# PEER experts: each gather brings four choices of 32 tokens instead of one choice of 128

### What does this kernel compute?

```python
def block(xb):                       # 128 tokens
    ...
    sc, pos = lax.top_k(cand, PEER_TOPK)
    eid = jnp.take_along_axis(cid, pos, axis=-1)
    g = jax.nn.softmax(sc, axis=-1)
    act = jax.nn.gelu(jnp.einsum('thed,td->the', u_tab[eid], xb), approximate=False)
    return jnp.einsum('the,thed->td', (g * act), v_tab[eid])
```

### What does the change do?

A gather now brings four choices of 32 tokens: partition 32k+i of slot j holds choice 4m+k of token 32(j%4)+i. PE multiplies the eight slots' rows with a 128x32 block matrix, and the result goes to the 32 output partitions of strip j%4. For the dots, `h` of a pass is copied into `hrep`, four times 128 partitions, by matmuls with slices of the identity ("copies"), and the picked ids and gates are reordered in the same way ("pickc"). `h` shrinks from four tiles to two, `gmod` from two rows to one, ids and gates to two passes; closing a pass works in place in `expert_sum` and hands it on two operations later.

```diff
 def rows8(q, half, first, last):                      # PE
     for j in range(RING):
         pe.wait_ge(diag_ready, q * RING + j + 1)
+        lo = SW * (j % STRIPS)
         for c in range(2):
-            mm = pe.matmul(expert_sum[:, c * 512:(c + 1) * 512], diag[:, j % NDIAG, :],
+            mm = pe.matmul(expert_sum[lo:lo + SW, c * 512:(c + 1) * 512], diag[:, j, :],
                            ring[:, j, D + c * 512:D + (c + 1) * 512],
-                           start=(first and j == 0), stop=(last and j == RING - 1))
+                           start=(first and j < STRIPS), stop=(last and j >= RING - STRIPS), skip_group_check=True)
         mm.then_inc(slots_free, 1)
...
+def copies(st):                                       # PE, before each pass
+    p = st[2]
+    for j in range(STRIPS):
+        for c in range(2):
+            n = J[st] + 2 * j + c
+            open_bank(n)
+            for k in range(STRIPS):
+                mm = pe.matmul(bank(n)[SW * k:SW * (k + 1), :], ident[:, SW * j:SW * (j + 1)], h[:, p % 2, c * 512:(c + 1) * 512],
+                               start=True, stop=True, skip_group_check=True)
+            mm.then_inc(bank_full[n % NB], 1)
+
+def pickc(st):                                        # PE, twice a pass
+    n = J[st]
+    open_bank(n)
+    pe.wait_ge(eg_ready, 2 * st[2] + part(st) + 1)
+    for j in range(STRIPS):
+        for k in range(STRIPS):
+            mm = pe.matmul(bank(n)[SW * k:SW * (k + 1), 32 * j:32 * j + 32].rearrange("p (e m) -> p e m", e=2), ident[:, SW * j:SW * (j + 1)],
+                           eg[:, :, :].rearrange("p e (m k) -> p e m k", k=STRIPS)[:, :, :, k], start=True, stop=True, skip_group_check=True)
+    mm.then_inc(bank_full[n % NB], 1)
...
-act.activation(diag[:, (j + k) % NDIAG, :], ident, ACT.Copy, scale=wexp[:, b + k:b + k + 1]).then_inc(diag_ready, 1)
+act.activation(diag[:, j + k, :], block_id, ACT.Copy, scale=wexp[:, b + k:b + k + 1]).then_inc(diag_ready, 1)
...
+def copies(st):                                       # ACT
+    for j in range(STRIPS):
+        for c in range(2):
+            copy_out(J[st] + 2 * j + c, hrep[:, j, c * 512:(c + 1) * 512], bank(J[st] + 2 * j + c)[:, :])
...
-def post_norm(tiles, s, y):                           # DVE
+def post_norm(tiles, y, taken):
     after = turns(tiles)
     for t in tiles:
-        after(dve.tensor_tensor(h[:, t, :], y if y is not None else h[:, t, :], gmod[:, s, :], ALU.mult))
-        if y is not None:
-            dve.sem_inc(sum_taken, 1)
+        after(dve.tensor_tensor(y(t), y(t), gmod[:, :], ALU.mult))
     for t in tiles:
-        after(dve.scalar_tensor_tensor(out=x[:, t, :], in0=x[:, t, :], scalar=ALPHA, in1=h[:, t, :], op0=ALU.mult, op1=ALU.add))
+        after(dve.scalar_tensor_tensor(out=x[:, t, :], in0=x[:, t, :], scalar=ALPHA, in1=y(t), op0=ALU.mult, op1=ALU.add))
     chains_end()
+    if taken:
+        dve.sem_inc(sum_taken, 1)
...
+def pickc(st):                                        # DVE
...
+    job_done(dve, n)
+    for k, dst in enumerate((eid, gates)):
+        ins = dve.tensor_copy(dst[:, lo:lo + E // 2].rearrange("p (m j) -> p m j", j=STRIPS),
+                              bank(n)[:, 0:E].rearrange("p (j e m) -> p e m j", j=STRIPS, e=2)[:, k])
...
 dve.wait_ge(row_in[j], (q + 1) * 16)
 r = ring[:, j, 0:D]
+if first and j < STRIPS:
+    job_drained(dve, first[0] + 2 * j + 1)
-dve.tensor_tensor_reduce(out=r, in0=r, in1=h[:, t, :], scale=1.0, scalar=0.0, op0=ALU.mult,
+dve.tensor_tensor_reduce(out=r, in0=r, in1=hrep[:, j % STRIPS, :], scale=1.0, scalar=0.0, op0=ALU.mult,
                          op1=ALU.add, accum_out=dots[:, b:b + 1]).then_inc(dots_ready, 1)
```

More of the change, by code:

```diff
@@ L42 @@
 PH, NK, TOPK = 8, 128, 16
+STRIPS = 4
+SW = P // STRIPS
 E = PH * TOPK
@@ L48 @@
 GROUP = 1
-NDIAG = RING
 NW = 3
@@ L54 @@
 LOWEST = -3.0e38
-C_ID, C_COS, C_SIN, C_IOTA, C_SUM, C_ONE, C_END = 0, 128, 256, 384, 400, 402, 403
+C_ID, C_COS, C_SIN, C_IOTA, C_BLK, C_ONE, C_END = 0, 128, 256, 384, 400, 432, 433
 Q_VB, Q_GB, Q_CB, Q_LG, Q_LB, Q_CW, Q_MQ, Q_MK, Q_END = 0, 4, 8, 12, 16, 20, 144, 148, 152
@@ L105, in picks, with copies @@
     def picks(t):
-        return [(f"pick{x}{half}", t // 4, t) for half in range(2) for x in "ab"]
-    walk = mod_pairs(0, (0, 1)) + [("norm", 0, 0)] + mod_pairs(0, (2, 3)) + [("msum", 0, 3)] + mixer0(0) + picks(0)[:2] + [("begin", 0, 0)]
+        return [(f"pick{x}{half}", t // 4, t) for half in range(2) for x in "abc"]
+    def copies(p):
+        return ("copies", p // 4, p)
+    walk = mod_pairs(0, (0, 1)) + [("norm", 0, 0)] + mod_pairs(0, (2, 3)) + [("msum", 0, 3)] + mixer0(0) + [copies(0)] + picks(0)[:3] + [("begin", 0, 0)]
     q = 0
@@ L127, in first_experts @@
     def first_experts(l, s, t):
-        for st in parts("r", 8, l, s)[4:] + picks(t)[2:] + picks(t + 1):
-            if st[0][:5] != "pickb":
+        for st in parts("r", 8, l, s)[4:] + picks(t)[3:] + picks(t + 1):
+            if st[0][:5] not in ("pickb", "pickc"):
                 experts(1)
@@ L135, in order @@
     experts(1)
-    spread(mixer0(1) + picks(2)[:2], 2 * GPT - 10)
-    experts(2)
+    spread(mixer0(1) + picks(2)[:3], 2 * GPT - 11)
+    experts(3)
     first_experts(0, 1, 2)
@@ L146, in order @@
     walk += [("heads", 1, 1)] + parts("merge", 4, 1, 1) + [("post", 1, 1), ("ln2", 1, 1)] + parts("r", 8, 1, 1)[:4]
-    walk += picks(4)[:2] + [("begin", 1, 0)]
+    walk += [copies(4)] + picks(4)[:3] + [("begin", 1, 0)]
     first_experts(1, 1, 4)
@@ L161, in order @@
             if stop % GPT == 0:
+                if stop // GPT not in (4, 6):
+                    out.append(copies(stop // GPT))
                 out.append(("close", stop // GPT - 1, 0))
@@ L191, in sooner @@
     for i in range(1, len(out) - 1):
-        if out[i][0] == "close" and out[i - 1][0] == "experts" and kind(out[i + 1][0]) in UNIT_STAGES + ("sc", "conv", "mod", "msum", "picka", "pickb"):
+        if out[i][0] == "close" and out[i - 1][0] in ("experts", "copies") and kind(out[i + 1][0]) in UNIT_STAGES + ("sc", "conv", "mod", "msum", "picka", "pickb"):
             out[i], out[i + 1] = out[i + 1], out[i]
@@ L206, in plan @@
         k = kind(name)
-        count = {"mod": 1, "msum": 1, "ln1": 4, "ln2": 4, "kv": 2, "rope": 3, "chan": 4, "mg": 1, "r": 4, "sc": 4, "gatesum": 1, "turnsum": 1, "score": 2,
+        count = {"mod": 1, "msum": 1, "copies": 8, "pickc": 1, "ln1": 4, "ln2": 4, "kv": 2, "rope": 3, "chan": 4, "mg": 1, "r": 4, "sc": 4, "gatesum": 1, "turnsum": 1, "score": 2,
                  "head": 4, "heads": 4}.get(k, 2 if k in UNIT_STAGES else 0)
@@ L241, in build @@
     PLAIN = UNIT_STAGES + ("mod", "msum", "kv", "mg")
-    SCALAR_WALK, VECTOR_WALK = sooner(WALK, PLAIN + ("sc",)), sooner(WALK, PLAIN + ("sc", "r"))
+    SCALAR_WALK, VECTOR_WALK = sooner(WALK, PLAIN + ("sc",)), sooner(WALK, PLAIN + ("sc", "r", "pickc"))
     first, second = (VECTOR_WALK.index(("close", p, 0)) for p in range(2))
@@ L258, in build @@
         x = sb("x", [P, TILES, D])
-        h = sb("h", [P, TILES, D])
+        h = sb("h", [P, NS, D])
+        hrep = sb("hrep", [P, STRIPS, D])
         ht = sb("ht", [P, KD, ST])
         rows = sb("rows", [P, 2, D])
-        gmod = sb("gmod", [P, 2, D])
+        gmod = sb("gmod", [P, D])
         lngb = sb("lngb", [P, 2, D])
@@ L273, in build @@
         rstd = sb("rstd", [P, 20])
-        gates = sb("gates", [P, TILES * E])
-        eid = sb("eid", [P, TILES * E], U32)
+        gates = sb("gates", [P, 2 * E])
+        eid = sb("eid", [P, 2 * E], U32)
         rows_idx = sb("rows_idx", [P, 2, RING], U32)
@@ L279, in build @@
         wexp = sb("wexp", [P, 2 * RING])
-        diag = sb("diag", [P, NDIAG, P])
+        diag = sb("diag", [P, RING, SW])
         small = sb("small", [P, 32])
@@ L341, in build @@
         left = cut(256)
+        eg = cut(E).rearrange("p (k n) -> p k n", k=2)
         assert at <= AREA - 1408
@@ L359, in build, with normed, column_of @@
         mparts = (ring_all[:, 10 * D:11 * D].rearrange("p (k n) -> p k n", k=2), arena[:, AREA - 1408:AREA - 384].rearrange("p (k n) -> p k n", k=2))
-        og = h[:, 0:2, :]
-        hh = h[:, 2:4, :]
+        og = hrep[:, 0:2, :]
+        hh = hrep[:, 2:4, :]
+        spare = {(0, 1): arena[:, 0:D], (1, 0): arena[:, AREA - 1408:AREA - 384]}
+        def normed(st, i):
+            return spare[st[1:]] if i and st[0] == "ln1" and st[1:] in spare else h[:, i, :]
+        def column_of(q):
+            return (q // GPT % 2) * E + q % GPT * RING
+        block_id = con[:, C_BLK:C_BLK + SW]
         bank_full = [sem(f"bank_full{i}") for i in range(NB)]
@@ L385, in build @@
         scexp_ready = sem("scexp_ready")
+        eg_ready = sem("eg_ready")
         eid_ready = sem("eid_ready")
@@ L482, in mod @@
                         unit(a["w_mod"][1], i * UW)
+                    sp.wait_ge(lngb_used, 4)
+                    mod_row(0, 1, 5, gmod[:, :], "gmod")
                     sp.wait_ge(eid_ready, 8)
@@ L540, in chan @@
```

(106 more changed lines are left out.)

6 lines of the change are left out of this document (2 added, 4 removed).

### What did one profiled run look like?

One profiled execution on the slowest core, in us unless ns is written; L12 is line 12 of the kernel. 1 busy time (PEld: TensorE's weight loads), 2 busy tenths in 40 slices (PEclk: granted clock), 3 DMA queues, 4 the chain that ended last, 5 costly groups with the idle time before them and its releaser, 6 DMA issues. The chain is left out here.

```text
span 2923.2 us, 26029 instructions
## 1 busy us (share of the span) xinstructions
PE 2223.6 (76%) x6928; PEld 1165.8 (40%) x6928; DVE 1660.8 (57%) x4003; ACT 901.3 (31%) x2699; POOL 984.0 (34%) x772
## 2 busy tenths in 40 slices
PE   5756595898678697877877868968865967778886
PEld 3535352463325362442222324546653622222222
DVE  1654569646685666677444454444445695455555
ACT  1120133434433333333333333322201333333333
POOL 0000233332243334334443434410002335656664
PEclk8777797998889899988998979979987989999999
DMA  6353597997689898989999989952335979999997
GB/s 240 136 202 127 235 426 302 366 404 301 276 325 378 350 398 357 392 340 389 427 427 393 427 349 426 423 212 86 115 122 209 405 300 394 427 398 427 427 428 333
DMA packets 137169, 957.32 MB, mean 327 GB/s; under 512 B 17096, under 2 KB 17608, under 8 KB 23248
## 3 DMA queue, kind: packets, MB, share of 16 engines
q0 software_dynamic: 110592, 805.36, 66.6%
q1 hardware_dynamic: 26464, 150.61, 13.7%
HBM read 954.76 MB, written 1.15 MB: 327 GB/s over the span
## 5 line engine op out<-in xcount | busy, mean ns | idle before, releaser
L775 PE MATMUL expert_sum<-ring,diag 128*128 128x512 f32 x3072 | 1479.3, 628 | 459.1 <-ACT diag L966 457.7
L622 POOL DMA_INDIRECT ring<-in_uv,rows_idx x768 | 983.8, 1281 | 1910.4 <-PE expert_sum L775 783.8
L1364 DVE CUSTOM_DVE_ANT_0 ring<-ring,h 128x1024 f32<-128x1024 f32 x768 | 923.7, 1223 | 743.2 <-DMA ring<-in_uv,rows_idx 739.1
L775 PEld LDWEIGHTS expert_sum<-ring,diag 128*128 128x128 f32 x3072 | 579.0, 198 | 1333.1 <-ACT diag L966 682.0
L958 ACT ACTIVATE gel<-dots 128x1 f32<-128x1 f32 x768 | 153.6, 200 | 1049.7 <-DVE dots L1364 1049.4
L966 ACT ACTIVATE diag<-con,wexp 128x128 f32<-128x128 f32 x768 | 308.4, 402 | 25.2
L646 PE MATMUL bank<-ht,w 128*128 128x256 f32 x1216 | 274.0, 385 | 4.7 <-ACT ht L867 3.2
L646 PEld LDWEIGHTS bank<-ht,w 128*128 128x128 f32 x1216 | 234.3, 194 | 46.5 <-issue 15.1
L961 ACT ACTIVATE wexp<-gel,gates 128x1 f32<-128x1 f32 x768 | 226.1, 294 | 39.7
L646 PE MATMUL bank<-w,ht 128*128 128x256 f32 x960 | 211.6, 382 | 2.6 <-ACT ht L935 1.6
L646 PEld LDWEIGHTS bank<-w,ht 128*128 128x128 f32 x960 | 183.5, 191 | 32.6 <-issue 7.9
(11 more groups left out here) (152 smaller groups left out, 1224.2 us busy)
## 6 DMA issues: line engine op xcount, KB each, us to landing
w<-in_w_mod SPq DMA_DIRECT2D x48, 1024.0 KB, 8.8
w<-in_w_q SPq DMA_DIRECT2D x24, 1024.0 KB, 5.0
w<-in_ml_w_in SPq DMA_DIRECT2D x18, 1024.0 KB, 5.1
w<-in_ab_w_in SPq DMA_DIRECT2D x14, 1024.0 KB, 7.2
ring<-in_uv,rows_idx POOLq DMA_INDIRECT x768, 13.4
w<-in_ab_w_out SPq DMA_DIRECT2D x8, 1024.0 KB, 9.2
rows<-mod_d SPq DMA_DIRECT2D x14, 512.0 KB, 7.2
w<-in_ml_w_out SPq DMA_DIRECT2D x4, 1024.0 KB, 5.0
```

Source lines behind the costliest of these rows:

```text
L622: pool.indirect_dma_start(out=ring[:, j % RING, :], out_offset=None, in_=a[f"uv{l}"][:, :], in_offset=bass.IndirectOffsetOnAxis(ap=rows_id ...
L775: mm = pe.matmul(expert_sum[:, c * 512:(c + 1) * 512], diag[:, j % NDIAG, :], ring[:, j, D + c * 512:D + (c + 1) * 512], start=(first and ...
L1364: dve.tensor_tensor_reduce(out=r, in0=r, in1=h[:, t, :], scale=1.0, scalar=0.0, op0=ALU.mult, op1=ALU.add, accum_out=dots[:, b:b + 1]).the ...
```

### What were the times without the change?

| | |
|---|---|
| time, median of 3 runs | 2928.86 us (2928.36 to 2930.27) |
| profiled execution | 2925.06 us, span 2923.2 us |
| mean granted TensorE clock | 0.895 of full |
| busy PE / DVE / ACT / POOL | 2223.6 / 1660.8 / 901.3 / 984.0 us |
| moved by DMA | 957 MB, of it 805 MB by the gathers |

### What happened to the run time?

New time over old: 1.0064, so slower.

The kernel after the change takes 2949.33 us (median of 5 runs, 2947.5 to 2952.95) against 2930.27 us before it (5 runs, 2928.36 to 2937.51; the first three of them gave the 2928.86 above): ratio 1.0064, 95% interval 1.0050 to 1.0079. It is 19 us slower, where 20 us faster was forecast. Its profiled execution has a span of 2945.5 us, and a mean granted clock of 0.869 (0.895 before).

A forecast was written before the change was run, and what follows sets the result against it. The prediction took the kernel, where the change acts, as bound first by the gathers (768, about 2.45 us each), with PE backlog in places. Its sum was 2929 - 35 + 15 = 2909 us, range 2872 to 2945 us.

The forecast's parts named there:

- the sum: Whole kernel: 2929 us before the change, less 35 us gained, plus 15 us added work, gives 2909 us.
- 15 us for all that is added: Charge for copies of h at six passes and twelve small reorderings, two of them on the path before the first gather.
- By rate the experts' stretches lose some 200 us, and PE's backlog holds part of it: Experts' stretches lose some 200 us against 427 GB/s; 730 to 1400 us has 208 gathers at 3.2 us each.
- The second matmul of a slot overlaps at best the first of the next: 0.44 us a slot in place of 0.87: PE's expert matmuls: pairs stay in one strip, neighbouring slots change strips; this helps only where PE has a backlog.
- 35 us come back: 25 us in 730 to 1400 us, 10 us around 438 to 730 and 2300 to 2400 us.
- two thirds of the slots are backlog: Of 208 slots in 730 to 1400 us: 60 us of PE time, more than half hidden by DVE's own work.
- Copies about 5 us on PE and ACT, behind the 10 us that DVE needs to close a pass: Copying h into six times eight banks costs about 5 us, hidden while DVE closes a pass.
- The way to the other side: Strips gain nothing, copies delay each pass's first dots 4 us, reorderings 2 us: 2969 us worst, 2945 likelier; slower 0.25.

### Why was the prediction wrong?

**The main cause.** The change has the gain that it was predicted to have, 32 us, and pays more than that back in three things beside it, of which the sum held only one. Overlap of strips gave 32 us (with all slots in one strip the kernel took 2967.0 us, with four strips 2935.5 us). Against it stand, first of all: groups of gathers that the change moved in the walk, the order of work, 22 us (2935.5 us, and 2913.8 us with the groups where they had been); the copies of h, 15 us (2920.1 us with the copies cut to 8 columns); and the start of the ring (the eight slots that the gathers fill) in SBUF, 14 us (2949.3 us, and 2935.5 us with the ring back on a multiple of 512 bytes). -32 + 22 + 15 + 14 is +19, as measured. Each of these differences is good to 6 to 8 us either way, and by the ratios to the kernel before in place of the medians they are 28, 25, 17 and 12 us, +26 in all; so the sum closes better than it needs to. The moved groups and the copies were undone one at a time, not together.

**The step that failed.** The forecast missed by 40 us (2909 against 2949). It took 35 us for the gain and 15 us for all that is added; measured were 32 us for the strips and 15 us for the copies. The two terms that it put at nothing make up 36 of the 40 us: the order of the work, 22 us, and the place of the ring, 14 us.

**"By rate the experts' stretches lose some 200 us, and PE's backlog holds part of it": the second half is right.** With the second of a slot's two expert matmuls left out of the kernel before, it took 2890.3 us, 39 us less.

**"The second matmul of a slot overlaps at best the first of the next: 0.44 us a slot in place of 0.87": wrong in the count and in the overlap, near in the saving by luck.** A float32 matmul instruction is two records in this trace: 768 slots of two instructions are 3072 records. The 32 records that took 13.97 us before the change are therefore eight slots, and a slot cost PE 1.75 us, not 0.87. That is more than DVE's 1.15 us from dot to dot, so PE, not DVE, set the pace when eight landed slots were worked off.

With strips, far more overlaps than one pair. Where PE came to eight slots with all diagonals ready, records of four slots started within 0.04 us of each other, and 0.43 us later the next four: 32 records took 3.68 us, 0.46 us a slot, against 13.92 us with all slots in one strip, both with the full clock granted. The Trainium skill, in TensorEngine Tiling (Array Packing), Key Properties, says that tiles operate independently and that different tiles can execute weight loads and matmuls in parallel. The trace agrees: 13.92 us became 3.68 us.

The kernel cannot use most of that. Where DVE comes back from other work to eight landed rows, their dots are still to be taken, and diagonals become ready only every 1.15 us (start us, us):

```profile
829.32 0.32 ACT L1007 ACTIVATE diag<-con,wexp 128x32 f32<-128x32 f32 x1
830.46 0.32 ACT L1007 ACTIVATE diag<-con,wexp 128x32 f32<-128x32 f32 x1
```

```profile
829.69 10.00 PE L793 MATMUL expert_sum<-ring,diag 128*32 128x512 f32 x32 [11.60 <-ACT diag L1007]
```

These 10.0 us are seven times 1.15 us and the last slot's 1.9 us: DVE's pace, 1.25 us a slot, and not a limit of the strips. Against 1.75 us that saves 0.5 us a slot, near the forecast's 0.44.

**"35 us come back": right in size,** 32 us measured. It rests on the step above and on the guess that two thirds of the slots are backlog, so the size is luck in part. It was also placed otherwise: 25 us were put into 730 to 1400 us, but by the starts of gathers, with one strip against four, 13 us are there when the second pass begins at 730 us, and 15 us more when the third begins at 1150 us.

**"Copies about 5 us on PE and ACT, behind the 10 us that DVE needs to close a pass": wrong in the path, and the 15 us charged for all that is added were right in size by luck.** Closing is not DVE's alone: in its middle it needs a square root from ACT. The program gives each engine one order of work, and the copies stand ahead of that root in ACT's. DVE waits 4.2 to 4.4 us for it at three borders, in place of 0.3; all its waits for roots rose from 6.0 to 18.2 us. At a fourth border DVE waits for a result of PE that stands behind PE's 7.4 us of copies, 9.7 us, and 4.5 us with the copies cut to 8 columns. With that cut the kernel took 15 us less. The reorderings of ids and gates were not measured apart. DVE's two copies for one take 0.2 us each, but PE now stands before them until DVE has picked:

```profile
PE bank L827 <- DVE arena L1399: 167.9, 11, 18.4
```

No run takes these 167.9 us of waits away. The four measured terms leave nothing over for them, within the error of their sum.

**Left out of the sum: the walk.** To have the ids reordered in time, the change gave one more group of gathers to the end of the second mixer's part, one less to those spread between the mixer's steps, and counted the new step among these. Spread anew, the first group of the second pass came to stand behind one more attention step and a piece of convolution. DVE came to it at 781.0 in place of 756.5 us, with all eight slots landed, and POOL issued nothing for 48 us. The prediction read what the new steps cost and not where the old ones went. With the groups back in their places, the kernel took 2913.8 us, 16 us less than before the change.

**Left out of the sum: addresses.** New sizes of tensors ahead of the ring moved its start from a multiple of 512 bytes to 128 past one. In the kernel before, moved by these 128 bytes alone, the steady rate fell from 427 to 419 GB/s (421 outside one slow slice) and the time rose by 19 us (ratio 1.0047, 1.0028 to 1.0065); in the kernel after, a gap of 384 bytes brought 427 GB/s and 14 us back. If every one of the 768 gathers felt the 0.029 us between 422 and 427 GB/s, it would be 22 us; that the rest is hidden where gathers run under other work is an argument, not shown.

**The way to the other side** that the prediction named (strips that do not overlap for pairs or only where DVE is last anyway, and later first dots) was in part the true one: first dots did come later, by the walk and by the root, and DVE was last in much of the backlog, but the strips overlapped and gave 32 us. Its 2945 us was near the 2949 measured, its reason was not.

### What carries over to other kernels?

When a change adds stages to a hand-made schedule, print the order of the work before and after and compare it first: here a few groups of gathers moved in it cost 22 us, two thirds of the gain. What is said to hide "behind" another engine's chain hides only if it does not stand, in the order of some engine's work, ahead of a link of that chain. And when tensors change size, keep the start of the buffer that the DMA engines write all the time where it was, or pad it, and look at the steady GB/s: 427 against 422 is a cause of its own. Before a price is worked out from a row, count what the row counts, and look for the engine that feeds it: PE's eight slots went from 13.9 to 3.7 us where it was last, and to 10.0 us where DVE was.

### What did the runs show of the hardware?

The rate of 8 KB gather packets depends on where in SBUF they land. With the ring on a multiple of 512 bytes, all but a few of the packets of the steady stretch took 309 ns. With the ring 128 bytes past, nearly all took 309 to 322 ns (99.7% in the kernel after), 313.6 ns in the mean in the kernel after and 315.0 ns in the kernel before with its ring moved, in an order that largely repeats every four gathers. While gathers run, the weight loads' 8 KB packets show the same: 97% of them at 309 ns with the ring on 512, about 42% with it 128 past, although their own target starts 128 past a multiple of 512 in both kernels; before the first gather about 80% of them are at 310 ns or less in both. So it is the gathers' target that counts, and not that a target starts off a multiple of 512 at all. Whether a multiple of 256 would do was not tried, and why it is so stays open.

The Trainium skill, in DMA: Bandwidth & Descriptors, How a descriptor splits into AXI transactions, says that a transaction must start at a multiple of 256 bytes, and that bytes fetched ahead of an unaligned start cost beats of 32 bytes each. It says so of what a descriptor reads, and here it is the written side that starts 128 bytes off. An estimate by that page, carried over to the written side: 128 bytes are 4 beats more on the 256 of a packet, so 309 ns become 313.8. The measured means of 313.6 and 315.0 ns lie near it; the spread from packet to packet, and the weight loads that reach 309 ns on such a start, do not fit, so the cause is not shown.

Float32 matmuls of 512 columns on 32 output partitions run four at once when they write four different strips: 32 records in 3.68 us, against 13.92 us in one strip, all diagonals ready and the full clock granted in both.

The mean granted clock fell with PE's work: 0.895 before, 0.869 after, 0.742 with one expert matmul of two left out, and that last kernel was the fastest of all. The kernels with four strips took 2949, 2935 and 2914 us at 0.869, 0.872 and 0.869, so the clock does not account for what separates them. No run changed the clock alone.
